# A feed-forward layer in two phases: second projection by seven half-block products, half the gated values through DRAM

## The diff under test

FFN1 now has two phases. In the first the gated values of all 22 tiles are made: tiles 0 and 1 by plain products (8 of half blocks), the other 20 with seven products in another form, in which three products accumulate onto the bank of an earlier one. Half the gated values (11 tiles) are stored to DRAM in the first phase and loaded again in the second; the others stay in SBUF. The second phase makes the output projection as a 2x2 block product as well: the contraction is cut into two halves of 11 tiles and the output features into two halves of 4 blocks, and seven products run over 11 steps each (4 x 128x128 by 128x512 in a step), with sums of weight half blocks on GpSimd (a few on VectorE), and sums and lows of the gated values on VectorE. Lows of weight units are on VectorE but for the two plain tiles. The squares for the first norm are added on GpSimd and totalled by one matmul per half instead of eight. In FFN2 all lows are made on VectorE, 8 blocks instead of 5 are loaded early into 8 more buffers instead of 9. SBUF places are given by address.

```diff
+PLAIN = 2
+INNER = ("P1", "P6", "P2", "P7", "P5", "P4", "P3")
+P1, P6, P2, P7, P5, P4, P3 = range(7)
+INNER_BANK = {P1: 0, P2: 0, P6: 1, P7: 1, P4: 1, P5: 2, P3: 2}
+SUM_OF = {P7, P6, P5, P3}
+T_ORDER = (P6, P7, P5, P4)
+HS_SUMMED = (P5, P6, P4, P7)
+OUTER = (
+    (((1, 0), (1, 1)), 1, ((0, 0),), 0, (((1, 0), 1), ((1, 1), -1))),
+    (((1, 1),), 0, ((1, 0), (0, 0)), -1, (((0, 0), 1), ((1, 0), 1))),
+    (((0, 1), (1, 1)), -1, ((1, 0), (1, 1)), 1, (((0, 0), 1),)),
+    (((0, 0), (1, 1)), 1, ((0, 0), (1, 1)), 1, (((0, 0), 1), ((1, 1), 1))),
+    (((0, 0), (0, 1)), 1, ((1, 1),), 0, (((0, 0), -1), ((0, 1), 1))),
+    (((0, 0),), 0, ((0, 1), (1, 1)), -1, (((0, 1), 1), ((1, 1), 1))),
+    (((1, 0), (0, 0)), -1, ((0, 0), (0, 1)), 1, (((1, 1), 1),)),
+)
+M2, M4, M7, M1, M5, M3, M6 = range(7)
+J_SEVEN = 4 * PLAIN
+J_OUT = J_SEVEN + 7 * (NF - PLAIN)
+NJ = J_OUT + 7 * HK
+HELD = 4
+INNER_POOL_LOWS = 4 * PLAIN
...
+def unit_of(j):
+    if j < J_SEVEN:
+        return "plain", j // 4, j % 4
+    if j < J_OUT:
+        return "seven", PLAIN + (j - J_SEVEN) // 7, (j - J_SEVEN) % 7
+    return "out", (j - J_OUT) // HK, (j - J_OUT) % HK
+def seven_unit(tile, i):
+    return J_SEVEN + 7 * (tile - PLAIN) + i
+def sum_engine(j):
+    kind, x, i = unit_of(j)
+    if kind == "plain":
+        return None
+    if kind == "seven":
+        return "pool" if i in SUM_OF else None
+    if len(OUTER[x][0]) < 2:
+        return None
+    return "dve" if x in (M7, M1) and i % 2 else "pool"
+def low_engine(j):
+    return "pool" if j < INNER_POOL_LOWS else "dve"
...
 def hi_engine(n):
-    return "pool" if n < B_CQ else "act"
+    return "pool" if n < B_CQ and n not in (B_K + 1, B_K + 2) else "act"
 def lo_engine(n):
+    if n in (B_K + 1, B_K + 2):
+        return "dve"
+    if n >= B_FFN2:
+        return "dve"
     return "pool" if n < B_CQ or SPLIT_AT[n] % 3 == 2 else "dve"
 def raw_slot(n):
-    return (FIRST + n) % RAWS if n < B_FFN2 else (RAWS + n - B_FFN2) % (RAWS + RAWS2)
+    return (n + 2) % RAWS if n < B_FFN2 else RAWS + n - B_FFN2 if n < B_FFN2 + RAWS2 else (n - B_FFN2 - RAWS2) % (RAWS + RAWS2)
...
 LOAD_ORDER = [*range(B_OUT + 8)]
-EARLY = (8, 10, 12, 18, 38)
+EARLY = (1, 4, 7, 10, 13, 16, 19, 22)
 for _j, _after in enumerate(EARLY):
...
+        def hidden_block(tile, t):
+            return (q1, q2)[t][:, tile - HK if tile >= HK else (tile + 1) % 3, :]
...
+            def store_hidden(tile):
+                for t in range(2):
+                    sp.wait_ge(uf_ready, 2 * tile + t + 1)
+                    sp.dma_start(spill[tile, t], hidden_block(tile, t)).then_inc(u_stored[(tile + 1) % 3], 16)
...
+            def load_hidden(t, n):
+                there, parts, to = hidden_in[t], (Q3_PARTS, Q4_PARTS)[t], (q3, q4)[t]
+                j0, j1 = parts[n]
+                sp.dma_start(to[:, j0:j1, :], spill[j0:j1, t].rearrange("j p n -> p j n")).then_inc(there[n], 16)
...
+            def plain_tile(tile):
+                for t in range(2):
+                    for i in range(4):
+                        j = 4 * tile + i
+                        if t == 0:
+                            pe.wait_ge(*low_made(j))
+                        elif tile == 1 and i % 2 == 0:
+                            pe.wait_ge(rms_ready, i // 2 + 1)
+                        hi, lo = unit_slot(j)
+                        for c in range(4):
+                            k = 4 * (i % 2) + c
+                            if tile == 0:
+                                pe.wait_ge(hs_ready, KD * t + k + 1)
+                            w = slice(c * P, (c + 1) * P)
+                            mm = passes(first_bank[4 * tile + 2 * t + i // 2], hi[:, w], lo[:, w], *input_block(k, t), k == 0, k == KD - 1)
+                        if t:
+                            mm.then_inc(unit_done, 1)
+                        elif i % 2:
+                            mm.then_inc(group_done, 1)
+                    if tile + t == 1:
+                        first_norm_total(tile)
...
+            def step(m):
+                i, j = divmod(m, HK)
+                hi, lo = unit_slot(J_OUT + m)
+                pe.wait_ge(*low_made(J_OUT + m))
+                pe.wait_ge(u_low, m + 1)
+                for d in range(4):
+                    if j == 0 and i >= 2:
+                        pe.wait_ge(x_added, added_through(i - 2, d))
+                    elif j == 0 and d == 0:
+                        pe.wait_ge(summed, 8 + 6 * (NF - PLAIN - 1) + (2, 6)[i])
+                    w = slice(d * P, (d + 1) * P)
+                    mm = passes(add_bank(i, d), hi[:, w], lo[:, w], u_his[m % HELD], u_los[m % HELD], j == 0, j == HK - 1)
+                mm.then_inc(unit_done, 1)
...
+            def after_product(tile, i):
+                n = tile - PLAIN
+                banks = [first_bank[3 * (tile % 2) + b] for b in range(3)]
+                b0, b1 = (hidden_block(tile, t) for t in range(2))
+                dve.wait_ge(unit_done, seven_unit(tile, i) + 1)
+                if i == P1:
+                    if tile > PLAIN:
+                        gate_hidden(tile - 1, 1)
+                elif i == P6:
+                    dve.wait_ge(copied, n + 1)
+                    dve.wait_ge(uf_ready, 2 * tile)
+                    dve.tensor_tensor(a_t[1], s_t, banks[1], ALU.add).then_inc(summed, 1)
+                elif i == P2:
+                    dve.wait_ge(uf_ready, 2 * tile - 1)
+                    dve.tensor_tensor(a_t[0], banks[0], rs1[:, 0, :], ALU.mult).then_inc(summed, 1)
+                elif i == P7:
+                    if 3 <= tile < HK + 3:
+                        dve.wait_ge(*stored(tile - 3))
+                    dve.tensor_tensor(b1, s_t, banks[1], ALU.add).then_inc(summed, 1)
+                elif i == P5:
+                    dve.wait_ge(summed, 8 + 6 * n + 3)
+                    dve.tensor_tensor(b1, b1, banks[2], ALU.add).then_inc(summed, 1)
+                elif i == P4:
+                    dve.tensor_tensor(b0, s_t, banks[1], ALU.add).then_inc(summed, 1)
+                    dve.wait_ge(summed, 8 + 6 * n + 5)
+                    scale_hidden(tile, 0)
+                    gate_hidden(tile, 0)
+                elif i == P3:
+                    dve.tensor_tensor(a_t[1], a_t[1], banks[2], ALU.add).then_inc(summed, 1)
+                    dve.wait_ge(summed, 8 + 6 * n + 6)
+                    dve.tensor_tensor(a_t[1], a_t[1], rs1[:, 1, :], ALU.mult).then_inc(a_scaled, 1)
+                    scale_hidden(tile, 1)
+            def sum_hidden(m):
+                dve.wait_ge(unit_done, hidden_slot_free(m))
+                (one, one_there), (two, two_there) = hidden_sources(m)
+                dve.wait_ge(*one_there)
+                dve.wait_ge(*two_there)
+                plus = OUTER[m // HK][3] > 0
+                dve.tensor_tensor(u_sums[m % HELD], one, two, ALU.add if plus else ALU.subtract).then_inc(u_sum, 1)
+            def rest_hidden(m):
+                dve.wait_ge(u_hi, m + 1)
+                dve.tensor_tensor(u_los[m % HELD], hidden_whole(m), u_his[m % HELD], ALU.subtract).then_inc(u_low, 1)
...
+            def add_out(n):
+                i, d, (r, t), sign = ADDS[n]
+                dve.wait_ge(unit_done, J_OUT + HK * (i + 1))
+                before = [o for o in range(n) if ADDS[o][1:3] == ADDS[n][1:3]]
+                if before:
+                    dve.wait_ge(x_added, before[-1] + 1)
+                else:
+                    dve.wait_ge(x1_in[r, t], 16)
+                xs = x1[:, 4 * r + d, half(t)]
+                dve.scalar_tensor_tensor(xs, add_bank(i, d), 0.5 * sign, xs, ALU.mult, ALU.add).then_inc(x_added, 1)
...
+            for j in range(J_SEVEN, NJ):
+                kind, x, i = unit_of(j)
+                if kind == "seven":
+                    after_product(x, i)
+                else:
+                    dve.wait_ge(unit_done, j + 1)
+                    if (x, i) == (M2, 0):
+                        gate_hidden(NF - 1, 1)
+                    if x and 4 <= i < 8:
+                        adds = [n for n, a in enumerate(ADDS) if a[0] == x - 1]
+                        share = len(adds) // 4
+                        for n in adds[share * (i - 4):share * (i - 3)]:
+                            add_out(n)
+                if j + HELD + 1 < NJ and sum_engine(j + HELD + 1) == "dve":
+                    add_unit(dve, j + HELD + 1)
+                m = j + HELD - J_OUT
+                if m >= 0 and j + HELD < NJ and hidden_summed(m):
+                    sum_hidden(m)
+                if j + HELD < NJ:
+                    rest_unit(dve, j + HELD)
+                    if m >= 0:
+                        rest_hidden(m)
+                if kind == "out":
+                    if x == M5 and i < 4:
+                        split_x(i)
+                    if x == M6 and i < 4:
+                        split_x(4 + i)
+                    if x == M6 and i >= 7:
+                        split_x(1 + i)
...
-            add_unit(pool, 0)
```

(218 more changed lines are left out.)

1146 lines of the change are left out of this document (485 added, 661 removed), and 7 rows, old and new, of the table PRODUCTS.

## The computation

```python
def rms_norm(x, g):
    y = x * lax.rsqrt(jnp.mean(x * x, axis=-1, keepdims=True) + RMS_EPS)
    return y * g

def swiglu(h, w_in, w_out):            # w_in (1024, 5632), w_out (2816, 1024)
    a, b = jnp.split(h @ w_in, 2, axis=-1)
    return (jax.nn.silu(a) * b) @ w_out

def reference(x, mem, positions, ...):
    x = x + 0.5 * swiglu(rms_norm(x, ffn1_norm), ffn1_w_in, ffn1_w_out)     # FFN1
    h = rms_norm(x, mix_norm)
    ...  # h @ w_in, then an mLSTM, a windowed attention and an attention on mem
    merged = (g_a * (y_a @ w_br_ml) + g_b * (y_b @ w_br_sw) + g_c * (y_c @ w_br_mx))
    x = x + merged @ w_out
    return x + 0.5 * swiglu(rms_norm(x, ffn2_norm), ffn2_w_in, ffn2_w_out)  # FFN2
```

## Baseline

| what | value |
|---|---|
| span of the profiled core | 1148.0 us |
| PE busy | 1085.4 us (95%), 4610 matmuls |
| VectorE (DVE) busy | 807.6 us (70%), 857 instructions |
| GpSimd (POOL) busy | 628.0 us (55%), 395 instructions |
| ScalarE (ACT) busy | 419.7 us (37%), 654 instructions |
| DMA | 115.61 MB, mean 101 GB/s |
| chain that ended last | PE 77%, DVE 16%, issue 3%, ACT 2%, DMA 2% |

### Its profile

One profiled execution on the slowest core, in us unless ns is written; L12 is line 12 of the kernel. 1 busy time (PEld: TensorE's weight loads), 2 busy tenths in 40 slices (PEclk: granted clock), 3 DMA queues, 4 the chain that ended last, 5 costly groups with the idle time before them and its releaser, 6 DMA issues.

```text
span 1148.0 us, 12500 instructions; the slowest of 8 cores (1122.6 to 1148.0 us)
## 1 busy us (share of the span) xinstructions
PE 1085.4 (95%) x4610; PEld 841.1 (73%) x4610; DVE 807.6 (70%) x857; ACT 419.7 (37%) x654; POOL 628.0 (55%) x395
## 2 busy tenths in 40 slices
PE   5788999999999999999999999997699999998998
PEld 3447888888888888888888887776489867546776
DVE  6999586776768594958586776988942442246998
ACT  5643232413233232323231413713202464126674
POOL 5767493948486675758493946869210112003554
PEclk8999999999999999999999999999599877887999
DMA  8111021121212111102021122214105665689993
GB/s 232 38 37 56 19 74 37 37 74 37 74 37 74 37 55 52 59 19 92 19 74 38 37 74 74 75 55 121 50 19 162 187 202 165 198 258 312 313 328 128
DMA packets 32893, 115.61 MB, mean 101 GB/s; under 512 B 3633, under 2 KB 3762, under 8 KB 32706
## 3 DMA queue, kind: packets, MB, share of 16 engines
q1 hardware_dynamic: 32656, 114.67, 31.7%
q10 hardware_dynamic: 178, 0.15, 0.0%
HBM read 114.29 MB, written 0.52 MB: 100 GB/s over the span
## 4 chain that ended last, share of the span: by engine, by line
PE 77%; DVE 16%; issue 3%; ACT 2%; DMA 2%; SPq 0%; DVEq 0%; ACTq 0%
PE pair L770 22%; PE pair L771 21%; PE pair L772 21%; DVE unit_los L545 3%; PE pair L962 2%; PE pair L1146 2%; DVE wlo L545 2%; DVE hs_sums L1559 2%; DVE lrow L1743 1%; PE pair L1037 1%; DMA x<-in_xT 1%; DVE hs_lo L1566 1%; PE pair L1171 1%; DMA raw<-in_weights 1%; ACT hs_sums L1249 1%
## 5 line engine op out<-in xcount | busy, mean ns | idle before, releaser
L770 PE MATMUL pair<-hs_hi,unit_his 128*128 128x512 f32 x616 | 248.9, 404 | 29.7 <-DVE hs_lo L1569 10.2
L601 POOL TENSOR_TENSOR unit_sums<-raw 128x512 f32<-128x512 f32 x110 | 156.0, 1418 | 200.4 <-PE pair L772 191.0
L771 PE MATMUL pair<-hs_lo,unit_his 128*128 128x512 f32 x616 | 246.5, 400 | 0.0
L772 PE MATMUL pair<-hs_hi,unit_los 128*128 128x512 f32 x616 | 246.3, 400 | 0.0
L1543 DVE SCALAR_TENSOR_TENSOR x<-pair,x 128x512 f32<-128x512 f32 x176 | 119.4, 688 | 87.6 <-PE pair L772 87.6
L616 POOL TENSOR_TENSOR unit_los<-unit_sums,unit_his 128x512 fp32r<-128x512 f32 x110 | 172.7, 1580 | 12.3 <-ACT unit_his L612 12.3
L770 PEld LDWEIGHTS pair<-hs_hi,unit_his 128*128 128x128 f32 x616 | 117.8, 191 | 64.5 <-issue 16.7
L612 ACT ACTIVATE unit_his<-unit_sums 128x512 fp32r<-128x512 f32 x110 | 69.2, 629 | 250.2 <-POOL unit_sums L601 250.2
L616 POOL TENSOR_TENSOR unit_los<-raw,unit_his 128x512 fp32r<-128x512 f32 x88 | 135.9, 1549 | 27.4 <-ACT unit_his L612 23.6
L770 PE MATMUL pair<-u_hi,unit_his 128*128 128x512 f32 x352 | 140.3, 399 | 2.2 <-DVE x L1543 2.2
L771 PE MATMUL pair<-u_lo,unit_his 128*128 128x512 f32 x352 | 139.8, 397 | 0.0
(11 more groups left out here) (386 smaller groups left out, 1878.1 us busy)
## 6 DMA issues: line engine op xcount, KB each, us to landing
raw<-in_weights SPq DMA_DIRECT2D x207, 512.0 KB, 4.9
x<-in_xT SPq DMA_DIRECT2D x3, 1024.0 KB, 15.5
x<-in_xT SPq DMA_DIRECT2D x2, 512.0 KB, 7.2
memx<-in_memT SPq DMA_DIRECT2D x1, 1024.0 KB, 5.0
out_x<-y_out SPq DMA_DIRECT2D x2, 256.0 KB, 2.0
cst<-in_constants SPq DMA_DIRECT2D x1, 321.0 KB
p_sw<-in_pos ACTq DMA_DIRECT2D x1, 96.0 KB
cols<-in_columns SPq DMA_DIRECT2D x1, 34.0 KB, 2.2
```

The source lines that it names most:

```text
L601: eng.tensor_tensor(unit_whole(j), one, two, ALU.add if PRODUCTS[UNITS[j][2]][1] > 0 else ALU.subtract).then_inc(unit_sum, 1)
L770: pe.matmul(dst, w_hi, m_hi, start=first, stop=False)
L771: pe.matmul(dst, w_hi, m_lo, start=False, stop=False)
L772: return pe.matmul(dst, w_lo, m_hi, start=False, stop=last)
```

## Expected

The prediction took the first FFN to be bound by TensorE, with the start as its other cost. From 1132.9 us it took 25 (matmuls), 27 (start) and 3 (FFN2), added 12 (second phase): 1090 us, range 1064 to 1118.

## Timing with the edit

The edit saved 2.4% of the run time.

The kernel became faster: the ratio of the times is 0.9763 (95% interval 0.9741 to 0.9786), that is 1105.6 and 1108.1 us against a median of 1134.0 us for the kernel before beside them. The median of all five executions is 1141.57 us, above the kernel before, because in each of them some cores were granted a lower clock for a while, in the two that the ratio uses two cores, which were 13 to 23 us longer than the other six.

A forecast was written before the change was run, and what follows sets the result against it.

The forecast's parts named there:

- 108 fewer matmuls at 0.233 us, 25 us off: FFN1: input products add 24 matmuls, output drops 132; net 108 fewer, all on the path, 25 us off.
- The distance of 0.233 us for all that is left: FFN1: matmuls take 0.233 us each, from 1073 in 250.00 us before; the forecast used this spacing throughout, without a gain.
- The start, 27 us off: First 100 us: 47 us lost before; two plain tiles need no sums, 20 us of loss left, some 27 us off.
- The first phase holds with all lows on VectorE: First phase of FFN1: 18 VectorE operations a tile, 12.4 us alone, fit within 19.6 us of PE.
- The second phase costs 12 us, in the third, fourth and last product: FFN1's output: VectorE needs 2.6 to 3.0 us a step against PE's 2.8; PE waits in three products, 12 us added.
- FFN2, 3 us off: FFN2: six lows a group on VectorE take 7.3 us, no more than before; near DMA and PE limits, 3 us off.
- The sum: Whole kernel: 1132.9 - 25 - 27 + 12 - 3 = 1090 us.
- The other side: Both FFN1 phases: VectorE operations all at 1.43 us, twenty tiles lose 120 us, above 1200 us; slower by over 0.3%: 0.06.

## Looking back

### Why the prediction was right in its direction, and which steps missed

The kernel got faster because FFN1 has fewer matmuls, starts with less waiting, and lets each matmul follow the last one sooner; its second phase gives back about half of that. By counts and times of a core that kept its clock in both, 1130.0 us became 1088.5 us: 25.2 us from 108 fewer matmuls, 25.9 us from the start, 18.5 us from a shorter distance between matmuls, 4.1 us behind FFN1, and 32.1 us lost in the second phase. The timed ratio of 0.9763 shows less of a gain than this core's 0.963, as two cores with a mean clock of 0.95 set the time; the prediction had no term for that.

- **108 fewer matmuls at 0.233 us, 25 us off.** Right: 25.2 us, a count times a distance; no run took it alone.
- **The distance of 0.233 us for all that is left.** This step missed: it took the distance from the trace of before and kept it. The steady first phase has 1105 matmuls in 250 us where 1073 were, at a granted clock of 1.00 in both. The cause is where the operands lie in SBUF, not the new order of work. With the whole upper part of SBUF 128 bytes higher and nothing else changed, the kernel after had 1073 in 250 us again and, by the cores that kept their clock, took about 10 us longer; with the weight units of the kernel before moved onto a multiple of 1024 bytes, its input matmuls went from 0.2333 to 0.2268 us and such cores took about 11 us less. The term is 18.5 us over all matmuls left, which the sum did not have; some 10 to 12 us of it is time won, in the first phase, while the second waits for other things (245.5 us in the shifted kernel, 245.8 us without the shift).
- **The start, 27 us off.** Right in size: the loss at the start went from 54.9 to 29.0 us, 25.9 us. It was read from the two traces (227 and 317 matmuls in the first 100 us); no run took the start alone.
- **The first phase holds with all lows on VectorE.** Right: in a steady stretch of 250.00 us PE is busy throughout and VectorE 176.24 us.
- **The second phase costs 12 us, in the third, fourth and last product.** The mechanism was right and its size was not, and a second cause was missing. The output projection's seven products take 36.3 us more than 924 matmuls at 0.2267 us. VectorE makes 25.2 us of it: 6.3 us in the third, 5.0 in the fourth, 1.5 in the fifth, 0.3 in the sixth and 12.1 us in the last product, and with the sums of gated values left out these five took 29.9 us each, the last 30.6. The estimate started from 0.69 us an operation and left too little for GpSimd beside it: sums and lows of the gated values and of the weight sums took 0.81 to 0.99 us on average, the lows of x, most of them in the last product, where GpSimd adds squares, 1.50 us. The other 11.1 us are in the first two products and come from DMA, which the sum left out: the gated values are loaded from DRAM just when weight half blocks are needed, and weights, their sums, highs and lows come late one after another. With each reload of gated values cut to 64 KB these two products fell from 37.4 and 33.3 us to 29.9 and 30.0 us on one core, with the load of x kept. Some 5 of the 36.3 us are PE at a granted clock of 0.50 in three stretches of 3.4 us, which the prediction did not expect either; with the sums of gated values left out the last product lost its waits and its stretch too.
- **FFN2, 3 us off.** Right in size: on six cores that kept their clock the median went from 110.4 to 106.9 us (109.7 to 108.0 us on the core of the sum above). With every third low back on GpSimd FFN2 took 109.3 us, VectorE busy 70.00 of 70.00 us; with all on VectorE it is busy 60.05 us and the DMA share is 1.00, so that by this share the weights are the limit now.
- **The sum.** 1090 us came close to the 1088.5 us of the core only because two misses cancel, which is luck: 18.5 us of gain not foreseen, and some 20 us too little for the second phase. The timed 1105.6 and 1108.1 us are 16 to 18 us above it, by the two cores at the lower clock.
- **The other side** (all of VectorE's operations at the contended 1.43 us, over 1200 us) did not come: with GpSimd busy 67.84 of 250.00 us in the first phase, where it was 165.34 us, only 26 of some 237 operations of VectorE in that stretch took 1.39 to 1.67 us, the others 0.70 us or less.

The Trainium skill ("SBUF — State Buffer", "Who interferes with whom") says that a VectorE instruction with two SBUF inputs contends with a GpSimd instruction that reads SBUF, and one with at most one SBUF input, outside the two-port modes, does not. This trace agrees: additions that read PSUM and one SBUF operand kept 0.679 us in the second phase, while of the 55 lows of summed gated values, which have two SBUF inputs, the 34 that hardly overlap a GpSimd instruction took 0.69 us and the 21 that do 1.47 us on average.

### What to carry to other kernels

Take the distance between two matmuls from a stretch in which PE never idles, and look at the start addresses of both operands before calling it fixed: here the layout by rounded addresses was worth 10 to 12 us, nearly half as much as the saved matmuls. When work is moved off GpSimd, count VectorE's operations per step of PE product by product, each at the duration that its neighbour on GpSimd allows, since the mean over a stage hides the product that is over its budget. Values kept in DRAM cost at the moment they come back, so it is worth trying to load them before the stage whose weights they compete with, or to spread them over it; neither was tried here.

### What the runs showed of the hardware

- A float32r matmul of 128x128 by 128x512 follows the last after 0.2267 us when the buffers of weights and of the moving operand both begin on multiples of 1024 bytes (each weight buffer holds four blocks, so that a block begins on a multiple of 512), and after 0.2333 us when the weights are 128 bytes further, or the moving operand begins 992 bytes past a multiple with the weights on one. This is independent of how busy GpSimd is (168.62 of 250.00 us in the run with 0.2268 us, 67.23 us in the shifted one with 0.2333 us). The Trainium skill ("SBUF — State Buffer", "Operand start alignment") asks for a start at a multiple of the element size and calls this a matter of legality; both layouts meet that, and still they differ by 6.6 ns a matmul. How fine the boundary has to be was not tried, nor whether the start of each operand counts or the place of one against the other.
- FFN2 reads its weights at 335 GB/s over 70 us with a DMA share of 1.00; with 10 of 70 us of VectorE freed, FFN2 took 2.4 us less by the medians of the cores that kept their clock.
- Half a microsecond after a wait of PE of 2.38 us the granted clock fell from 1.00 to 0.50 (2.4 to 1.2 GHz) for 3.4 us in which PE was busy; matmuls stood 0.43 us apart in it and 0.23 us after it.
